# Returning layer 1's expert rows by one-hot products on PE, with a new order of weight loads and modulation jobs

**Profiler page.** One profiled execution on the slowest core, in us unless ns is written; L12 is line 12 of the kernel. 1 busy time (PEld: TensorE's weight loads), 2 busy tenths in 40 slices (PEclk: granted clock), 3 DMA queues, 4 the chain that ended last, 5 costly groups with the idle time before them and its releaser, 6 DMA issues.

```text
span 1347.6 us, 14028 instructions
## 1 busy us (share of the span) xinstructions
PE 1061.3 (79%) x5468; PEld 609.9 (45%) x5468; DVE 489.5 (36%) x1013; ACT 352.8 (26%) x687; POOL 111.4 (8%) x178
## 2 busy tenths in 40 slices
PE   2799999977999599998776379999687687787760
PEld 0378785632455355543232268876334232232220
DVE  2443466655455333420000663465455310000003
ACT  2242227563021033320000452245611010000001
POOL 1100003100101300000000200020000100000001
PEclk9899999988997699999999569999787689999995
DMA  9951329039427899999997830039134599999963
GB/s 324 387 176 63 125 73 317 19 122 337 151 89 279 319 359 346 350 370 427 428 428 288 308 110 4 0 96 392 59 110 157 208 424 428 427 427 427 428 256 109
DMA packets 75400, 341.90 MB, mean 254 GB/s; under 512 B 8340, under 2 KB 10419, under 8 KB 63036
## 3 DMA queue, kind: packets, MB, share of 16 engines
q1 hardware_dynamic: 57888, 284.71, 53.8%
q0 software_dynamic: 16576, 53.34, 11.1%
q10 hardware_dynamic: 864, 2.87, 0.6%
HBM read 326.58 MB, written 25.19 MB: 261 GB/s over the span
## 4 chain that ended last, share of the span: by engine, by line
PE 54%; DMA 22%; DVE 13%; ACT 5%; issue 3%; SPq 2%; POOL 0%; POOLq 0%; DVEq 0%; ACTq 0%
DMA sb_ring<-in_w_exp 19%; PE ps L879 15%; PE ps L812 6%; PE ps L654 5%; PE ps L655 5%; PE ps L656 5%; DVE sb_r L1396 3%; SPq L512 2%; DVE sb_z L1396 2%; PE ps L720 2%; PE ps L692 2%; PE ps L599 2%; PE ps L707 2%; DMA sb_ring<-in_w_ada 2%; PE ps L920 1%
## 5 line engine op out<-in xcount | busy, mean ns | idle before, releaser
L879 PE MATMUL ps<-sb_ring,sb_z 128*32 128x512 f32 (+2 forms) x1344 | 284.8, 622 | 54.2 <-DMA sb_ring<-in_w_exp 50.7
L879 PEld LDWEIGHTS ps<-sb_ring,sb_z 128*32 128x32 f32 (+2 forms) x1344 | 105.5, 137 | 217.6 <-issue 217.2
L654 PE MATMUL ps<-sb_win_hi,sb_h_hi 128*128 128x512 f32 (+3 forms) x368 | 143.4, 390 | 19.4 <-DVE sb_win_lo L1396 17.4
L655 PE MATMUL ps<-sb_win_lo,sb_h_hi 128*128 128x512 f32 (+3 forms) x368 | 142.2, 386 | 0.0
L656 PE MATMUL ps<-sb_win_hi,sb_h_lo 128*128 128x512 f32 (+3 forms) x368 | 141.9, 386 | 0.0
L920 PE MATMUL ps<-sb_ring,sb_r 128*32 128x512 f32 (+1 forms) x576 | 98.1, 622 | 27.5 <-DMA sb_ring<-in_w_exp 27.4
L1396 DVE TENSOR_TENSOR sb_win_lo<-sb_ring,sb_win_hi 128x512 fp32r<-128x512 f32 (+1 forms) x112 | 73.0, 671 | 121.5 <-ACT sb_win_hi L1115 121.5
L1115 ACT ACTIVATE sb_win_hi<-sb_ring 128x512 fp32r<-128x512 f32 (+1 forms) x112 | 66.8, 614 | 145.6 <-PE ps L656 145.6
L1911 DVE COPY sb_z<-ps 128x512 f32<-128x512 f32 x19 | 13.1, 692 | 238.8 <-PE ps L920 230.7
L812 PE MATMUL ps<-sb_ring,sb_transposed 128*128 128x512 f32 x192 | 88.6, 620 | 4.3 <-ACT sb_transposed L1079 3.6
L654 PEld LDWEIGHTS ps<-sb_win_hi,sb_h_hi 128*128 128x128 f32 x368 | 73.7, 200 | 36.3 <-issue 13.8
(11 more groups left out here) (213 smaller groups left out, 1282.8 us busy)
## 6 DMA issues: line engine op xcount, KB each, us to landing
sb_ring<-in_w_exp SPq DMA_DIRECT2D x96, 2048.0 KB, 18.4
sb_ring<-in_w_ada SPq DMA_DIRECT2D x24, 2048.0 KB, 15.9
sb_ring<-in_w_in SPq DMA_DIRECT2D x10, 2048.0 KB, 20.7
y_scratch<-sb_z POOLq DMA_DIRECT2D x19, 512.0 KB, 10.7
y_scratch<-in_zeros POOLq DMA_DIRECT2D x17, 512.0 KB, 14.0
sb_ring<-in_w_out SPq DMA_DIRECT2D x4, 2048.0 KB, 17.7
sb_z<-mod_scratch POOLq DMA_DIRECT2D x10, 512.0 KB, 5.4
sb_ring<-in_w_in SPq DMA_DIRECT2D x2, 1536.0 KB, 6.8
```

The source lines that it names most:

```text
L654: mm(o, x_hi, w_hi[:, lo:hi], start=(k == 0), stop=False)
L655: mm(o, x_hi, w_lo[:, lo:hi], start=False, stop=False)
L879: last = mm(ps[at, m, :], xgT[n % 2][:, k, at], ring[:, blocks[half] % RING, k * F:(k + 1) * F], start=(k == 0), stop=(k == KD - 1))
```

**Old kernel.**

- time, median of three runs: 1345.4 us (1341.02 to 1350.52)
- the profiled execution, its own time: 1349.53 us
- its span in the profile: 1347.6 us
- PE busy: 1061.3 us (79%)
- DVE busy: 489.5 us (36%)
- ACT busy: 352.8 us (26%)
- POOL busy: 111.4 us (8%)
- DMA: 341.90 MB, mean 254 GB/s
- chain that ended last: PE 54%, DMA 22%, DVE 13%, ACT 5%

**Reference program.**

```python
for l in range(DEPTH):                                   # DEPTH = 2
    mod, mod_c = silu(c) @ w_ada[l] + b_ada[l], silu(c_ctx) @ w_ada[l] + b_ada[l]
    sh1, sc1, gt1, sh2, sc2, gt2 = split(mod, 6)         # the same for mod_c
    h = rms(x, n1_g) * (1 + sc1) + sh1                   # the same for the context
    # one input projection (1024 -> 2944); three attention forms: GQA, neighbourhood, retention
    x = x + gt1 * merge(o_a, o_n, o_r, rg, mix_g, w_out)
    h2 = rms(x, n2_g) * (1 + sc2) + sh2
    x = x + gt2 * moe(h2)                                # layer 0: the context rows too
return rms(x, final_g)

def moe(h):                                              # 16 experts, two per token
    gates = top2_of_best_group(softmax(h @ w_router + b_router))
    for e in range(16):
        out += gates[:, e] * ((silu(h @ w1[e]) * (h @ w3[e])) @ w2[e])
```

**Change tried.** Layer 1's expert rows are no longer stored and gathered. The product that makes the slots' token numbers also makes each slot's weight. When a tile's `w2` product is done, DVE scales it by the slot's weight and the gate row while evicting it, and writes two one-hot matrices (slot by token). Four products of 128x512 on PE give the tile's share of `X`, and DVE adds them to `X`. Layer 0 keeps store, gather and `combine`.

The order of the stream also changes. The first block of layer 0's `w_in` is loaded ahead of modulation jobs 4 and 5, which PE runs within the projection; six modulation jobs (16 to 21) move into layer 1's retention, five of them out of layer 0's routing.

```diff
-ADA_RET = range(6, 12)
-ADA_MERGE = [range(12, 14), range(21, 22)]
-ADA_ROUTE = [range(14, 17), range(22, 23)]
-ADA_SLOTS = [range(17, 21), range(23, 24)]
+ADA_RET = [range(6, 12), range(16, 22)]
+ADA_MERGE = [range(12, 14), range(22, 22)]
+ADA_ROUTE = [range(14, 15), range(22, 23)]
+ADA_SLOTS = [range(15, 16), range(23, 24)]
...
-STREAM = [("ada", ADA_START), ("ada", ADA_NORM), ("win", 0), ("ada", ADA_RET), ("ada", ADA_MERGE[0]), ("wout", 0),
-          ("ada", ADA_ROUTE[0]), ("ada", ADA_SLOTS[0]), ("moe", 0), ("win", 1),
-          ("ada", ADA_MERGE[1]), ("wout", 1), ("ada", ADA_ROUTE[1]), ("ada", ADA_SLOTS[1]), ("moe", 1)]
+STREAM = [("ada", ADA_START), ("win", 0, 0), ("ada", ADA_NORM)] + [("win", 0, n) for n in range(1, N_WIN)] + [
+    ("ada", ADA_RET[0]), ("ada", ADA_MERGE[0]), ("wout", 0), ("ada", ADA_ROUTE[0]), ("ada", ADA_SLOTS[0]), ("moe", 0)] + [
+    ("win", 1, n) for n in range(N_WIN)] + [
+    ("ada", ADA_RET[1]), ("ada", ADA_MERGE[1]), ("wout", 1), ("ada", ADA_ROUTE[1]), ("ada", ADA_SLOTS[1]), ("moe", 1)]
...
 # PE, projection
+                        if l == 0 and n == 1 and k == 2:
+                            for ada_job in ADA_NORM:
+                                ada_total(ada_job)
...
+                    if l == 0 and i == 1:
+                        pe.wait_ge(proj_act, 1)
+                        pe.wait_ge(proj_dve, 1)
+                        for ada_job in ADA_NORM:
+                            ada_parts(ada_job)
 # PE, retention
-                    if l == 0:
-                        ada_parts(ADA_RET[2 * pair])
+                    ada_parts(ADA_RET[l][2 * pair])
                     pe.wait_ge(rscore_w, ret_job(l, pair, nj - 1, 1) + 1)
                     output(pair, (0, 1))
-                    if l == 0:
-                        ada_total(ADA_RET[2 * pair])
+                    ada_total(ADA_RET[l][2 * pair])
+                    if nj > 2:
                         output(pair, (2,))
-                        ada_parts(ADA_RET[2 * pair + 1])
-                        ada_total(ADA_RET[2 * pair + 1])
+                    ada_parts(ADA_RET[l][2 * pair + 1])
+                    ada_total(ADA_RET[l][2 * pair + 1])
 # PE, experts
+                def back(j):
+                    pe.wait_ge(own_rows, j + 1)
+                    for q, (t, half) in enumerate(BACK):
+                        if q % LT == 0:
+                            pe.wait_ge(y_scaled, 2 * j + half + 1)
+                        if j and q == 0:
+                            pe.wait_ge(back_x, 4 * j)
+                        mm(ps[:, BACK_BANK[q], :], own[j % 2][:, t * P:(t + 1) * P],
+                           ybuf[(TILES_BEFORE[l] + j) % 2][:, half * HALF:(half + 1) * HALF],
+                           start=True, stop=True).then_inc(back_mm, 1)
...
                     h(j, 1)
+                    if l and j:
+                        back(j - 1)
                     if j + 1 < TILES[l]:
                         xT(j + 1)
+                    if l and j:
+                        pe.wait_ge(back_x, 4 * j)
                     aT(j)
                 y(TILES[l] - 1)
+                if l:
+                    back(TILES[l] - 1)
 # DVE, experts
+                def rows_owned(j):
+
+                    for t in range(LT):
+                        last = V.tensor_scalar(own[j % 2][:, t * P:(t + 1) * P], const("iota"), slot_row[t][:, j:j + 1],
+                                               None, ALU.is_equal)
+                    last.then_inc(own_rows, 1)
+
+                def y_scaled_by_gate(j):
+                    n = TILES_BEFORE[l] + j
+                    for half in range(2):
...
+                        V.scalar_tensor_tensor(out=ybuf[n % 2][:, cols], in0=ps[:, 2 + half, :], scalar=slot_w[:, j:j + 1],
+                                               in1=moe_gate[0][:, cols], op0=ALU.mult, op1=ALU.mult).then_inc(y_scaled, 1)
+
+                def x_added(j):
+                    if j:
+                        dve.wait_ge(back_x, 4 * j)
+                    for q, (t, half) in enumerate(BACK):
+                        cols = slice(half * HALF, (half + 1) * HALF)
+                        dve.wait_ge(back_mm, 4 * j + q + 1)
+                        tt(X[:, t, cols], X[:, t, cols], ps[:, BACK_BANK[q], :], ALU.add).then_inc(back_x, 1)
...
-                    if j:
+                    if j and l == 0:
                         y_moved(j - 1)
+                    if j and l:
...
+                        rows_owned(j - 1)
+                        y_scaled_by_gate(j - 1)
                     gated(j)
+                    if j and l:
+                        x_added(j - 1)
                     if j + 1 < TILES[l]:
                         xT_moved(j + 1)
...
-            combine(1, range(LT))
+            dve.wait_ge(back_x, 4 * TILES[1])
+            dve.sem_inc(moe_x, LT)
```

More of the change, by code:

```diff
@@ L83 @@
             _b += 1
-    else:
[L85 to L89, removed]
+    elif _kind == "win":
+        if _b % RING == RING - 1:
+            HOLES.append(_b)
+            _b += 1
+        WIN_AT[_what].append(_b)
+        _b += 1
+    else:
+        {"wout": WOUT0, "moe": MOE0}[_kind][_what] = _b
+        _b += {"wout": N_WOUT, "moe": N_MOE}[_kind]
+assert len(HOLES) == DEPTH and all(w[0] < h < w[-1] for w, h in zip(WIN_AT, HOLES))
 ADA_BLOCK = tuple(_ada_first)
 N_FIRST = 6
-ADA_BATCH_ENDS = (13, 20, 21, 23)
+ADA_BATCH_ENDS = (13, 15, 21, 23)
 def q_tiles(l):
@@ L252, in trunk @@
     h2_d = [nc.dram_tensor(f"h2_scratch{l}", [q_tiles(l) * P, D], F32).ap() for l in range(DEPTH)]
[L253 removed]
+    y_d = nc.dram_tensor("y_scratch", [P * SLOT_T[0], D], F32).ap()
     with ExitStack() as ctx:
@@ L318, in trunk @@
         slot_tok = R1[:, 1, 128:128 + SLOT_T[0]].bitcast(U32)
+        slot_row = [R1[:, 1, 256 + 32 * t:256 + 32 * t + SLOT_T[1]] for t in range(LT)]
+        slot_w = R1[:, 1, 320:320 + SLOT_T[1]]
         tables_flat = R1[:].rearrange("p a b -> p (a b)")
@@ L387, in trunk @@
         comb_mul, moe_x, fin_ready = sem("comb_mul"), sem("moe_x"), sem("fin_ready")
+        y_scaled, own_rows, back_mm, back_x = sem("y_scaled"), sem("own_rows"), sem("back_mm"), sem("back_x")
+        ov_y, ov_back, ov_x = sem("ov_y"), sem("ov_back"), sem("ov_x")
         def full(b):
-            skipped = sum(h < b and h % RING == b % RING for h in HOLES)
+            skipped = sum(h < b and h % RING == b % RING for h in [*range(FIRST_BLOCK), *HOLES])
             return w_full[b % RING], 16 * (b // RING + 1 - skipped)
@@ L415, in ada_bank @@
         def ada_bank(job):
-            return RET_ADA_BANK if job in ADA_RET else ROUTE_BANK.get(job, job % 2)
+            if job in ADA_NORM:
+                return proj_bank(0, job - ADA_NORM[0])
+            return RET_ADA_BANK if any(job in jobs for jobs in ADA_RET) else ROUTE_BANK.get(job, job % 2)
         ret_outT = z[:, :, R_K:R_K + P]
@@ L473, in trunk @@
         yg = [Z[:, 2048 * i:2048 * (i + 1)].rearrange("p (k c) -> p k c", k=2) for i in range(NT)]
+        own = [Z[:, 8192 + 256 * i:8448 + 256 * i] for i in range(2)]
+        BACK = [(t, half) for half in range(2) for t in range(LT)]
+        BACK_BANK = (7, 2, 3, 6)
         moe_gate = [Z[:, NT * IN_COLS - D * (2 - s):NT * IN_COLS - D * (1 - s)] for s in range(2)]
@@ L510, in load @@
                 if b >= RING:
-                    sp.wait_ge(w_used, b - RING + 1)
+                    free = next((WIN_AT[l][-1] for l in range(DEPTH) if HOLES[l] == b - RING), b - RING)
+                    sp.wait_ge(w_used, free + 1)
                 sp.dma_start(dst, src).then_inc(full(b)[0], 16)
@@ L531, in _ @@
             ada(ADA_START)
-            ada(ADA_NORM)
             for l in range(DEPTH):
                 for n in range(N_WIN):
+                    if l == 0 and n == 1:
+                        ada(ADA_NORM)
                     if l and n == 1:
@@ L590, in ada_parts @@
                     pe.wait_ge(ada_ev, 22 if job >= 22 else 14)
-                elif job in ADA_RET:
+                elif any(job in jobs for jobs in ADA_RET):
                     pe.wait_ge(ada_ev, job)
@@ L843, in slot_tokens @@
                     pe.wait_ge(slot_onehot, 2 * l + (1 if i < uses // 2 else 2))
-                    last = mm(ps[:, 7, P:P + tiles], lane_is[:, i * P:(i + 1) * P], tile_is[:, i * tiles:(i + 1) * tiles],
-                              start=(i == 0), stop=(i == uses - 1))
+                    if l == 0:
+                        out, src = ps[:, 7, P:P + tiles], tile_is[:, i * tiles:(i + 1) * tiles]
+                    else:
+                        out = ps[:, 7, P:P + 2 * tiles].rearrange("p (a b) -> p a b", a=2)
+                        src = tile_and_w[:, :, i * tiles:(i + 1) * tiles]
+                    last = mm(out, lane_is[:, i * P:(i + 1) * P], src, start=(i == 0), stop=(i == uses - 1))
                 last.then_inc(slot_mm, 1)
@@ L975, in tile @@
                     last.then_inc(ov_pe[l], 1)
+                    if l:
```

(105 more changed lines are left out.)

143 lines of the change are left out of this document (86 added, 57 removed).

**Estimate beforehand.** The prediction took layer 1's expert stage to be bound by the weight stream. Its terms, -13 -6 -4 -4 +8 +1, summed to -18 us, giving 1327 us, between 1312 and 1340.

**Effect.** The edit saved 0.89% of the run time.

The changed kernel takes 1334.1 us (median of 9 runs, 1326.2 to 1337.8) against 1346.2 us before (9 runs, 1341.0 to 1350.5): a ratio of 0.9911, 95% interval 0.9886 to 0.9935, or 12 us less. The gain of 0.9% is clear of the noise.

The account below looks back on a forecast made before the run.

Parts of the forecast that it names:

- The end: From layer 1's last expert matmul to the last normalisation: products replace store, gather, weighting and sums, estimated 13 us less.
- Layer 1's experts: Layer 1's expert stage: removing seven stores frees 9 us of weight stream, 3 us lost on PE, net gain 6.
- PE rather than DMA sets the pace: Layer 1's experts: product and sums exposed in all eight tiles, 40 us, about 1372 us; slower had chance 0.05.
- The start: Layer 0's input projection: starts about 9 us sooner, but two modulation jobs now sit in it; net 4 us gained.
- Layer 0's routing: Layer 0's routing: five jobs leave, first gather falls from 10.87 us to about 6; 4 us gained.
- Layer 1's retention: Layer 1's retention: six jobs enter, 14 us of PE between DVE steps, 8 us counted as lost.
- Slot making: Slot making: 1 us counted as lost.

**Why the prediction held at the end and missed in the retention.**

The main cause of the 12 us is that layer 1's expert rows are returned by one-hot products instead of a store and a gather: with this alone, and the old order of weight loads and modulation jobs, the kernel ran at 0.985 of the time before (0.9812 to 0.9888), 20 us less. The new order alone made it slower, 1.0048 (1.0032 to 1.0064), 6.5 us more. The two together give 0.9911.

The prediction was 1327 us, 18 us less, within 1312 to 1340: the direction and the range held, and the gain was a third smaller than the point said. A gain of more than 1% had a chance of 0.68; the 0.9% that came lies within 1%, which had 0.27. For the return by products it had counted 13 and 6 us, and these 19 were near the 20; for the order it had counted 1 us lost, and there it missed by more than 5. Step by step:

- **The end, said 13 us less:** 13.8 in the traces (22.9 us from the last expert product to the last normalisation became 9.0). The agreement is in part luck. One of its terms was mis-sized by half: products were priced at 0.43 us because a piece of the chain had 32 matmuls in 13.74 us. Those are 16 products; the profile records an f32 product of 512 columns as two matmuls. Four took 3.70 us here, 0.92 each. For the same reason the sixteen small products that a modulation job was said to have are eight. All four stood in line behind the last `w2` product, 3.7 us for some 1.6 expected with the eviction. What the forecast left for the branch and the norm made up for it: of its 9.2 us an eviction and two sums at 0.7 us each and two products at 0.43 us take 3.0, so 6.2 us were left, and branch and norm took 4.7 (1311.87 to 1316.55), the branch 0.2 of them.
- **Layer 1's experts, said 9 us less for the stores and 3 lost on PE:** the mechanism was right: the stage is bound by the weight stream, and the stores took bandwidth from it. With the eight tiles stored again, to a buffer that nobody reads, the kernel lost 9.8 us of its gain; in the traces the stage itself became 6.4 us longer, where the seven stores within it take 8.6 us at 427 GB/s. The price on PE was right with the products alone, where the stage became 6.1 us shorter, so that 3 of the 9 were lost; it was too low in the changed kernel, where the stage became 3.6 us shorter and 5 were lost. With the six moved jobs back in their old places it took 240.3 us, as with the products alone (240.2), both at a granted clock of 0.98; in the changed kernel it took 242.7 us at 0.95. Why is not shown. At the last tile no load is left to wait for, and products, sums and transposes stand in the open; there is 5.9 us from the end of the last `w3` products (1294.57) to the first `w2` product (1300.42), where it was 3.9.
- **PE rather than DMA sets the pace, named as the way to slower (product and sums exposed in all eight tiles, about 1372 us):** it didn't. With every return product issued twice, 29 us more on PE, 10.5 us showed by the ratios, and 5.2 us in the traces from the first expert product to the end.
- **The start, where the first block of input weights is loaded ahead of two modulation jobs, said 4 us less:** the first projection matmul came 8.5 us earlier and the two modulation jobs that now lie in it made the projection 5.0 us longer, 3.5 us in these two traces. In the other kernels the output projection began at 330.3 to 333.0 us with the new start and at 332.5 in the one with the old, so the gain is not sure. In time it can't be seen: with the six other jobs put back to their old places but the early first block kept, the kernel ran at 0.9873, and with the old order throughout at 0.985.
- **Layer 0's routing, which five modulation jobs left, said 4 us less:** 5.9 us. The first gather of expert rows fell from 10.87 to 4.41 us, with DMA's share in the stretch down from 0.56 to 0.36; with the five jobs back in that routing it was 11.54 us again.
- **Layer 1's retention, which six modulation jobs entered, said 8 us more, is the step that failed:** it became 15.8 us longer (41.98 to 57.75 us). The prediction priced the jobs at 14 us of PE and counted nearly half of that as hidden between DVE steps. The price was too low, as each job also has a second product of 1.0 us: six jobs at 2.9 us are 17.6 us. And little was hidden: PE took the jobs in the order of the code, ahead of products that the next step needs. The retention's output product, which had followed the second scores at once (955.88 us before), now stood 2.9 us behind a job's products (941.97 to 944.91 us). PE's busy time in the stretch rose by 11.6 us (23.4 to 34.9, at a granted clock of 0.77 before and 0.88 after), and waits between PE, ACT and DVE within each job came on top. With two PSUM banks in turn for the jobs, so that a job no longer waits until DVE has added the bias of the one before, the stretch fell by 4.5 us, to 53.2 us. Only one of the six had been there before, in 8.4 us in which PE waits for the merge; it cost nothing in that place, which the change left empty. With the six jobs put back to their old places the stretch took 42.1 us and the kernel ran at 0.9873 of the time before, some 5 us below the changed kernel though the intervals overlap a little, at the price of layer 0's gather.
- **Slot making, said 1 us more:** nothing; layer 1's routing, which holds it, took 76.0 us for 76.4.

Sizes summed from the two traces, in the order of time: the start -3.5, layer 0's routing -5.9, its experts -3.2, the passage to layer 1 -1.5, layer 1's retention +15.8, its routing -0.3, its experts -3.6, the end -13.8 and -0.6 behind the last normalisation. Before rounding they make -16.7 us, the difference of the spans. The 3.2 in layer 0's experts, whose code is the same, isn't the change's for certain: with the new order and the old return that stage took 277.8 us, 0.4 less than before, and over the eight kernels it lay between 274.2 and 278.2. What is left between these sums and the 12 us of the medians is the spread between executions, some 10 us wide for either kernel.

The Trainium skill, page "FP8 and Floating Point Precision", section "TensorE Precision Notes", says that a true FP32 matmul makes four passes through the array. The trace agrees: in the projection, whose operands are rounded first, products of 512 columns follow each other every 0.23 us, and the f32 products took 0.86 us (16 in 13.74 us) to 0.92 us. The Trainium skill, page "DMA: Bandwidth & Descriptors", section "Where 436 GB/s comes from", puts the ceiling of the ports at 435.2 GB/s. The 427 GB/s of the expert stage is 2% below that.

**What to carry to other kernels.**

A round trip through DRAM at the very end of a kernel is worth all of its steps, 14 us here for a last store of 0.5 MB and the gathers behind it, and a small product with a one-hot matrix can replace it; where a weight stream sets the pace, the stores that vanish pay once more, here 6.4 of the 8.6 us that their bytes take. Before moving work into a stage because an engine idles there, look at what stands behind it in that engine's queue: here PE was idle for 18.6 of the 42.0 us of layer 1's retention, and work of 17.6 us placed ahead of products that were waited for still made the stretch 15.8 us longer, while the job that had stood where PE waits for the merge was free. And time each part of a combined change alone: here one half gained 1.5% and the other gave back 0.5%.

**What the runs showed of the hardware.**

DMA moved 427 GB/s from 1110 to 1210 us both before and after the change, while PE's busy time in that stretch rose from 76.4 to 89.1 us; the stream didn't feel PE's load. Layer 0's first gather by row numbers, 0.5 MB, took 10.9 to 11.5 us in the three kernels with five more weight loads in that stretch, and 4.3 to 4.7 us in the five without. In the kernel before, the gather ran beside weight loads, DMA moving 423 GB/s in all (445 to 456 us); in the changed kernel DMA had moved next to nothing in the 11 us ahead of it (430 to 441 us).
